# Norm weights multiplied in ahead of the root, a root table loaded ahead, two output tiles' parts in turn, and large ScalarE and VectorE steps taken apart

**Profiler page.** The page is one execution under the profiler, slowest core; times in us unless marked ns, Lnnn a source line. Parts: engine busy times, 40 slices in busy tenths (PEclk is TensorE's granted clock), DMA queues, the critical chain, the costliest instruction groups (busy, mean ns, idle before and its releaser), DMA issues.

```text
span 3713.1 us, 76279 instructions
## 1 busy us (share of the span) xinstructions
PE 3541.2 (95%) x29380; PEld 3457.7 (93%) x29380; DVE 2300.7 (62%) x3322; ACT 1831.9 (49%) x2588; POOL 257.9 (7%) x328
## 2 busy tenths in 40 slices
PE   7989899999999898999898999999989999989998
PEld 7989899999999898888788999999988999989998
DVE  5987666556665535666656665566558558665554
ACT  4664555444444534444435554444445464574443
POOL 2761100000000000000002000000010000000000
PEclk9999999999999999999999999999999999999999
DMA  5555566566656543212135666666655655547664
GB/s 160 161 148 162 145 180 175 168 188 177 177 167 177 153 129 99 64 52 63 52 92 148 180 181 176 194 181 181 175 152 140 171 144 153 160 128 190 187 183 136
DMA packets 1103743, 561.77 MB, mean 151 GB/s; under 512 B 23043, under 2 KB 1101461, under 8 KB 1103525
## 3 DMA queue, kind: packets, MB, share of 16 engines
q1 hardware_dynamic: 1102309, 554.58, 53.1%
q0 software_dynamic: 624, 2.13, 0.2%
q10 hardware_dynamic: 608, 2.23, 0.2%
HBM read 556.77 MB, written 2.10 MB: 151 GB/s over the span
## 4 chain that ended last, share of the span: by engine, by line
issue 92%; POOLq 7%; PE 0%; POOL 0%; DVE 0%; ACT 0%; DMA 0%; DVEq 0%; ACTq 0%
POOLq L824 4%; POOLq L485 1%; POOLq L2472 0%; PE ps L499 0%; DVE arena L530 0%; POOLq L2545 0%; POOLq L2548 0%; PE ps L2446 0%; DVE ps L526 0%; POOLq L488 0%; PE ps L494 0%; POOLq L486 0%; POOL arena L487 0%; ACT L511 0%; POOLq L483 0%
## 5 line engine op out<-in xcount | busy, mean ns | idle before, releaser
L324 DVE TENSOR_TENSOR w_lo<-raw,w_hi 128x1024 fp32r<-128x1024 f32 (+1 forms) x1136 | 1350.5, 1200 | 858.5 <-ACT w_hi L318 851.6
L318 ACT ACTIVATE w_hi<-raw 128x1024 fp32r<-128x1024 f32 (+1 forms) x1136 | 1142.2, 1015 | 608.6 <-PE ps L358 346.4
L356 PE MATMUL ps<-x_hi,w_hi 128*128 128x272 f32 (+1 forms) x2816 | 805.3, 286 | 17.7 <-DVE x_lo L524 17.7
L440 PE MATMUL ps<-x_hi,w_hi 128*128 128x256 f32 (+1 forms) x2640 | 757.9, 287 | 59.0 <-DVE w_lo L324 24.9
L357 PE MATMUL ps<-x_lo,w_hi 128*128 128x272 f32 (+1 forms) x2816 | 804.7, 286 | 0.0
L358 PE MATMUL ps<-x_hi,w_lo 128*128 128x272 f32 (+1 forms) x2816 | 804.6, 286 | 0.0
L441 PE MATMUL ps<-x_lo,w_hi 128*128 128x256 f32 (+1 forms) x2640 | 749.9, 284 | 0.0
L442 PE MATMUL ps<-x_hi,w_lo 128*128 128x256 f32 (+1 forms) x2640 | 749.6, 284 | 0.0
L440 PEld LDWEIGHTS ps<-x_hi,w_hi 128*128 128x128 f32 x2640 | 505.1, 191 | 67.9 <-DVE w_lo L324 27.0
L356 PEld LDWEIGHTS ps<-x_hi,w_hi 128*128 128x128 f32 x2816 | 535.5, 190 | 19.5 <-issue 19.4
L357 PEld LDWEIGHTS ps<-x_lo,w_hi 128*128 128x128 f32 x2816 | 535.6, 190 | 0.0
(11 more groups left out here) (511 smaller groups left out, 4807.3 us busy)
## 6 DMA issues: line engine op xcount, KB each, us to landing
raw<-ffn_w_up SPq DMA_DIRECT2D x352, 512.0 KB, 4.6
raw<-w_in SPq DMA_DIRECT2D x232, 512.0 KB, 3.8
raw<-cd_w_in SPq DMA_DIRECT2D x100, 512.0 KB, 3.8
raw<-ffn_w_down SPq DMA_DIRECT2D x128, 384.0 KB, 3.4
raw<-ab_w_in SPq DMA_DIRECT2D x80, 512.0 KB, 4.5
raw<-ffn_w_down SPq DMA_DIRECT2D x128, 320.0 KB, 3.4
raw<-w_out SPq DMA_DIRECT2D x48, 512.0 KB, 4.0
raw<-ab_w_out SPq DMA_DIRECT2D x32, 512.0 KB, 4.0
```

Of the source, the lines that this page charges most:

```text
L318: nc.scalar.activation(w_hi[:, j % SLOTS, 0:kt], raw[:, j % RING, 0:kt], ACT.Copy).then_inc(rounded, 1)
L324: nc.vector.tensor_tensor(w_lo[:, j % SLOTS, 0:kt], raw[:, j % RING, 0:kt], w_hi[:, j % SLOTS, 0:kt].bitcast(F32), ALU.subtract).then_inc( ...
L356: nc.tensor.matmul(acc, w_hi[:, j % SLOTS, k, 0:w], mh, start=first, stop=False)
L440: nc.tensor.matmul(acc, w_hi[:, j % SLOTS, k, 0:w], mh, start=(k0 + k == 0), stop=False)
```

**Timings so far.**

| what | us |
|---|---|
| median of 3 runs | 3699.12 |
| lowest and highest run | 3692.69 and 3700.07 |
| the profiled execution's own time | 3714.82 |
| span of its profile | 3713.1 |
| TensorE matmuls busy in the span | 3541.2 (95%) |
| VectorE busy | 2300.7 (62%) |
| ScalarE busy | 1831.9 (49%) |

**Task.**

```python
def rmsnorm(x, g):
    y = x32 * lax.rsqrt(jnp.mean(x32 * x32, axis=-1, keepdims=True) + EPS)
    return (y * g.astype(jnp.float32)).astype(x.dtype)
def conv_ffn(h, w_up, dw, w_down):
    u = causal_dwconv(h @ w_up, dw)
    val, gate = u[..., :D_FF], u[..., D_FF:]
    return (jax.nn.silu(gate) * val) @ w_down
...
        hn = rmsnorm(h, norm_mix[i])
...
        h = h + mix.astype(h.dtype)
        h = h + conv_ffn(rmsnorm(h, norm_ffn[i]), ffn_w_up[i], ffn_dw[i], ffn_w_down[i]).astype(h.dtype)
...
        gates = jax.nn.sigmoid(gate_logits.astype(jnp.float32).reshape(bsz, s, N_BRANCH, D_MODEL))
        x = x + jnp.sum(gates * branch_out, axis=2).astype(x.dtype)
    return rmsnorm_2(x, final_norm_w)
```

**Modification.** At the norms after the first, a one-column Sqrt into a scrap column is issued on entering the norm, so that the table is loaded there. At norms 1 to 3 the products with the norm weight (`early`) are made before the root, 11 of the 16 tiles on VectorE and 5 on ScalarE, and the multiplication with the reciprocal root is then one broadcast operation for each group; where the products are split, the groups are of 2, 2, 4, 4 and 4 tiles and no longer four of 4. In the AB projection, the up-projections and the CD projection, the two parts of each of the first two jobs are ordered first, first, second, second (`pairs`): once in AB and CD, in both pairs of jobs of every pass in the up-projections. In the third block more mix tiles (`MIXED` 6) are done branch by branch, the HGRN and RG-LRU steps go by function with both halves at positions of their own, the gate is made with Tanh where it was Sigmoid, and the short convolution's steps in AB are spread over positions.

```diff
 BRANCHES = (2, 0, 1)
-MIXED = 4
+MIXED = 6
 MIX = [(n, u) for n in BRANCHES for u in range(MIXED)] + [(n, u) for u in range(MIXED, DK) for n in BRANCHES]
...
-    def __init__(self, n, jobs):
+    def __init__(self, n, jobs, pairs=0):
         self.n, self.jobs, self.base = n, jobs, 0
         self.parts = [x for u, (kt, _, _) in enumerate(jobs)
                       for x in (((u, 0, kt - kt // 2), (u, kt - kt // 2, kt // 2)) if kt > PART else ((u, 0, kt),))]
+        for v in range(0, 4 * pairs, 4):
+            self.parts[v + 1], self.parts[v + 2] = self.parts[v + 2], self.parts[v + 1]
         self.first = [min(v for v, x in enumerate(self.parts) if x[0] == u) for u in range(len(jobs))]
...
         jobs += [(CW, P, lambda i, half=half, u=u: abo[:, CW * half:CW * (half + 1), P * u:P * (u + 1)]) for u in range(DK)]
-    ph["ab"] = Phase(1, jobs)
+    ph["ab"] = Phase(1, jobs, 1)
     def ffn(layer):
         for f in range(2):
             up = a["ffn_w_up"][layer]
             val, gate = tiles(up, f * FH * P, 2), tiles(up, D_FF + f * FH * P, 2)
-            ph[f"up{layer}{f}"] = Phase(FH // 2, [gate[0], val[0], gate[1], val[1]])
+            ph[f"up{layer}{f}"] = Phase(FH // 2, [gate[0], val[0], gate[1], val[1]], 2)
             down = a["ffn_w_down"][layer].rearrange("(k p) n -> p k n", p=P)
...
         jobs += [(CW, P, lambda i, half=half, u=u: cdo[:, CW * half:CW * (half + 1), P * u:P * (u + 1)]) for u in range(DK)]
-    ph["mid"] = Phase(1, jobs)
+    ph["mid"] = Phase(1, jobs, 1)
     ffn(1)
...
-        def operand(u, k):
-            if ready is not None and u == 0 and k % 4 == 0:
-                pe.wait_ge(ready, k // 4 + 1)
-            return hi[:, k, 0:n_cols], lo[:, k, 0:n_cols]
-
         def body(i):
-            for u, (kt, w, _) in enumerate(p.jobs):
-                bank_free(pe, name, i, u)
-                multiply_job(pe, p, i, u, ps[0:w, bank(name, u), 0:n_cols],
-                             lambda k: operand(u, k), kt, w, True, True)
-        if p.n == 1:
-            body(0)
-        else:
-            with pe.Fori(0, p.n) as i:
-                body(i)
+            for v, (u, k0, n) in enumerate(p.parts):
+                if k0 == 0:
+                    bank_free(pe, name, i, u)
+                j, (kt, w, _) = p.base + v, p.jobs[u]
+                acc = ps[0:w, bank(name, u), 0:n_cols]
+                pe.wait_ge(split, i * len(p.parts) + (j + RING + 1))
+                for k in range(n):
+                    if ready is not None and u == 0 and k0 + k in NORM_FIRST:
+                        pe.wait_ge(ready, NORM_FIRST.index(k0 + k) + 1)
+                    mh, ml = hi[:, k0 + k, 0:n_cols], lo[:, k0 + k, 0:n_cols]
+                    nc.tensor.matmul(acc, w_hi[:, j % SLOTS, k, 0:w], mh, start=(k0 + k == 0), stop=False)
+                    nc.tensor.matmul(acc, w_hi[:, j % SLOTS, k, 0:w], ml, start=False, stop=False)
+                    last = nc.tensor.matmul(acc, w_lo[:, j % SLOTS, k, 0:w], mh, start=False, stop=(k0 + k == kt - 1))
+                last.then_inc(multiplied, 1)
+        with pe.Fori(0, p.n) as i:
+            body(i)
...
-    def norm_scalar(act, n, c0, split_out, behind=None, after=None, hi=x_hi):
+    NORM_FIRST = [0, 2, 4, 8, 12]
+    NORM_GROUPS = [slice(k, end) for k, end in zip(NORM_FIRST, NORM_FIRST[1:] + [DK])]
+    QUARTERS = [slice(4 * g, 4 * g + 4) for g in range(4)]
+    XN_BEFORE = {1: 4, 2: 9, 3: 14, 4: 19, 5: 23, 6: 28}
+    SCALED_BY_ACT = 5
+
+    def norm_scalar(act, n, c0, split_out, behind=None, after=None, hi=x_hi, gain=None):
         w = T - c0
-        for g in range(4) if behind is None else ():
-            t = slice(4 * g, 4 * g + 4)
+        nc.scalar.activation(scrap[:, n:n + 1], eps[:, 0:1], ACT.Sqrt)
+        for g, t in enumerate(QUARTERS) if behind is None else ():
             if after is not None:
-                act.wait_ge(norm_xn, 4 * after + g + 1)
+                act.wait_ge(norm_xn, XN_BEFORE[after] + g + 1)
             nc.scalar.activation(xn[:, t, 0:w], h[:, t, c0:T], ACT.Square).then_inc(norm_sq[n], 1)
+        for k in range(DK - SCALED_BY_ACT, DK) if gain is not None else ():
+            nc.scalar.activation(xn[:, k, 0:w], h[:, k, c0:T], ACT.Copy, scale=gain(k)).then_inc(norm_scaled, 1)
         act.wait_ge(norm_sum, n + 1)
         nc.scalar.activation(ps[:, 3, 0:w], ps[:, 2, 0:w], ACT.Sqrt, bias=eps[:, 0:1], scale=1.0 / D).then_inc(norm_std, 1)
-        for g in range(4) if split_out else ():
-            t = slice(4 * g, 4 * g + 4)
-            act.wait_ge(norm_xn, 4 * n + g + 1)
+        for g, t in enumerate(NORM_GROUPS) if split_out else ():
+            act.wait_ge(norm_xn, XN_BEFORE[n] + g + 1)
             nc.scalar.activation(hi[:, t, 0:w], xn[:, t, 0:w], ACT.Copy).then_inc(norm_hi[n], 1)
-    def norm_vector(dve, n, c0, gain, to=None, hi=x_hi, lo=x_lo):
+    def norm_vector(dve, n, c0, gain, to=None, hi=x_hi, lo=x_lo, early=False):
         w = T - c0
         def low(g):
-            t = slice(4 * g, 4 * g + 4)
+            t = NORM_GROUPS[g]
             dve.wait_ge(norm_hi[n], g + 1)
             nc.vector.tensor_tensor(lo[:, t, 0:w], xn[:, t, 0:w], hi[:, t, 0:w].bitcast(F32), ALU.subtract).then_inc(norm_lo[n], 1)
+        for k in range(DK - SCALED_BY_ACT) if early else ():
+            nc.vector.tensor_scalar(xn[:, k, 0:w], h[:, k, c0:T], gain(k), None, ALU.mult)
         dve.wait_ge(norm_std, n + 1)
         nc.vector.reciprocal(ps[:, 3, 0:w], ps[:, 3, 0:w])
         dve.drain()
-        for g in range(4):
-            for k in range(4 * g, 4 * g + 4):
+        groups = QUARTERS if to is not None else NORM_GROUPS
+        for g, t in enumerate(groups):
+            if early:
+                if t.stop == DK:
+                    dve.wait_ge(norm_scaled, SCALED_BY_ACT * n)
+                rstd = ps[:, 3, 0:w].unsqueeze(1).to_broadcast([P, t.stop - t.start, w])
+                mm = nc.vector.tensor_tensor(xn[:, t, 0:w], xn[:, t, 0:w], rstd, ALU.mult)
+            for k in range(t.start, t.stop) if not early else ():
                 mm = nc.vector.scalar_tensor_tensor(out=xn[:, k, 0:w] if to is None else to(k), in0=h[:, k, c0:T],
...
             dve.drain()
-            low(3)
+            low(len(groups) - 1)
...
+    def short_at(t, step):
+
+        return s_at(t) + ((0.1, 0.1, 0.1, 0.5, 0.6) if t == CW - 1 else (1.1, 1.1, 3.1, 3.6, 5.1))[step]
+
     def ab_scalar(act):
...
             for t in range(CW):
-                yield s_at(t) + 0.5
+                yield short_at(t, SC_K)
                 act.wait_ge(s_made, t + 1)
...
                 for t in range(SC_K):
-                    yield s_at(k) + 0.1
+                    yield short_at(k, t)
                     dve.drain()
...
                 nc.vector.tensor_tensor(ab_sb[:, k], ab_sb[:, k], dst, ALU.mult).then_inc(s_made, 1)
-                yield s_at(k) + 0.6
+                yield short_at(k, SC_K + 1)
                 dve.wait_ge(s_hi_made, k + 1)
...
                 return xm_hi[:, k, 0:CD_W], xm_lo[:, k, 0:CD_W]
-            if u == 0 and k % 4 == 0:
-                pe.wait_ge(norm_lo[2], k // 4 + 1)
+            if u == 0 and k in NORM_FIRST:
+                pe.wait_ge(norm_lo[2], NORM_FIRST.index(k) + 1)
             return xm_hi[:, k, 0:T], xm_lo[:, k, 0:T]
...
     HG_T = order(*[f"x{n}" for n in range(STEPS)])
-    HG_AT = [82 + 2.3 * n for n in range(STEPS + 1)]
+    HG_READY = (76, 78, 80, 82)
+    HG_AT = [86 + 2.3 * n for n in range(STEPS + 1)]
     hh_v, hh_s, hh_t = trio("hh")
...
     l_xc, l_r, l_i, l_h, l_z = slot(9), slot(4), slot(1), slot(3), slot(10)
-    l_u = view(arena, 5 * SLOT, CW // 2, S2)
+    l_u = slot(5)
+    LRU_STEP = [LRU_AT + 6.5 + 1.3 * n for n in range(12)]
     l_lam = view(lam_at, 0, 5, CW)
...
             act.wait_ge(summed, g - 3)
-        nc.scalar.activation(gate[:, g % 4], ps[:, bank("two", u), 0:S2], ACT.Sigmoid).then_inc(drained[bank("two", u)], 1)
+        nc.scalar.activation(gate[:, g % 4], ps[:, bank("two", u), 0:S2], ACT.Tanh, scale=0.5).then_inc(drained[bank("two", u)], 1)
     def branch_vector(dve, u, g):
         x = h[:, MIX[g][1], META:]
         result_ready(dve, ph["two"], 0, u)
         result_out(dve, "two", 0, u - 1)
-        nc.vector.tensor_tensor(gate[:, g % 4], ps[:, bank("two", u), 0:S2], gate[:, g % 4], ALU.mult).then_inc(drained[bank("two", u)], 1)
+        nc.vector.scalar_tensor_tensor(out=gate[:, g % 4], in0=gate[:, g % 4], scalar=1.0, in1=ps[:, bank("two", u), 0:S2],
+                                       op0=ALU.add, op1=ALU.mult).then_inc(drained[bank("two", u)], 1)
         dve.drain()
-        nc.vector.tensor_tensor(x, x, gate[:, g % 4], ALU.add).then_inc(summed, 1)
+        nc.vector.scalar_tensor_tensor(out=x, in0=gate[:, g % 4], scalar=0.5, in1=x, op0=ALU.mult, op1=ALU.add).then_inc(summed, 1)
...
         done = lambda ins: ins.then_inc(hg_s, 1)
-        upto(HG_AT[0] - 6)
+        upto(HG_READY[0])
         act.wait_ge(ssd_v, SSD_V["o_c"])
```

(81 more changed lines are left out.)

**Effect.** Run time stayed within half a per cent, down by 0.38%.

The changed kernel takes 3689.12 us (median; 3662.27 to 3691.38) beside 3698.92 us for the kernel before (3684.87 to 3717.98): ratio 0.9962, interval 0.9948 to 0.9977. It is faster by 9.8 us, a third of the 31 us that were forecast.

What follows compares the result with a forecast made beforehand. TensorE was taken to bound the kernel, so only its holes could be won: 6 (three norms) + 5 (other norms) + 20 (waits inside projections) = 31 us of 3699, predicting 3668 us, range 3643 to 3694.

Steps and rivals of the forecast that it cites:

- The new norms, forecast to give 11 us: Norms: 6 us from three norms with an earlier TensorE restart, together about 5 us from the other norms.
- 20 us together: Inside the projections: about half of TensorE's 25.9 us split-weight and 13.3 us gate-buffer waits to go, 20 us.
- 2 us for each of norms 1 to 3: Three norms: restart 2.6 us earlier, 2 us kept at each because TensorE restarts at reduced clock; 6 us.
- 5 us for the others: Other norms: they lose the table load or get the smaller group, together about 5 us.
- The chain up to the restart: First FFN norm: 1.28 us table load leaves the path, five ScalarE copies eat that, smaller first group restarts TensorE earlier.
- 2.6 forecast: First FFN norm: TensorE restarts near 417.2 instead of 419.80, 2.6 us earlier.
- the granted clock of 0.58: Norm restarts: TensorE restarts at a granted clock of 0.58, so 2 us is kept for each norm.
- two tiles' parts in turn: Norm restarts: alternating parts of two tiles gives TensorE work while the later groups come.
- one part of 24 matmuls in 2.93 us: Mid projection: TensorE issues matmuls without a gap, 2.93 us for a part of 24, so only holes can be won.
- The way to lose that was named: Up-projection: alternating starves it, bank drained within 2.93 us; 0.3 us stalls cost 53 us, giving 3721; slower chance 0.09.

**Why the forecast of 31 us was three times the measured gain.**

**The main cause of the small gain** is that one part of the change took back about half or more of what another brought. The third block's part alone made the kernel 24 us faster. The new norms, forecast to give 11 us, made the changed kernel slower: with their first groups put back from two tiles to four, and nothing else, it took 3672.52 us, ratio 0.9919 (0.9899 to 0.9940), against 0.9962 (0.9948 to 0.9977) and, timed again, 0.9951 (0.9925 to 0.9977) with the groups of two. That is 12 to 16 us.

**What made the kernel faster was the third block.** Its part alone (more mix tiles branch by branch, steps by function, Tanh in the gate) took the kernel from 3701.27 to 3677.05 us, ratio 0.9938 (0.9914 to 0.9961). The forecast gave it and the spread steps of the AB mixer 20 us together, as half of TensorE's 25.9 us of waiting for split weights and 13.3 us for a gate buffer. The size was about right, the composition was not. The gate waits went wholly, and with them the half clock behind them: the granted clock was 0.76 in the 35 us around the two waits and 1.00 in the same place of the changed kernel. Of the weight waits 15.9 us lay ahead of norm 1, where the AB steps were spread, and they rose to 17.4 us; in the third block they fell from 9.0 to 3.2 us. The AB steps weren't run alone. Lost time adds up, over a trace, how much later than 118 ns behind the one before TensorE's matmuls start, wherever that is over 165 ns; by it the third block's part alone is worth 21.8 us.

**The norms were the wrong term; this is the step that failed.** The forecast kept 2 us for each of norms 1 to 3, since TensorE restarts earlier on a smaller group, and 5 us for the others, for which it worked out no path. With the norms' part alone the kernel took 3696.06 us beside 3699.82, ratio 0.9991 (0.9968 to 1.0013), and with all norms put back in the changed kernel it took 3671.21 us, 13.9 us less than the changed kernel timed with it. The chain up to the restart was read rightly: the five copies ahead of the root eat the time of the table load, and TensorE restarts 2.5 us earlier at norm 1 (2.6 forecast). But it restarts on two tiles, stands still for 0.67 us ahead of the third group, and runs at half the clock for 8.2 us where the kernel before did for 3.6. In three traces with the small groups, 240 matmuls later 0.6 or 0.7 us of the 2.5 are left at norm 1, 0 to 0.6 us at norm 2, between -1.4 and 1.2 us at norm 3, and at norms 4 and 5 together between -0.1 and 0.8 of 3.6 to 4.4 us. The forecast discounted for the half clock behind a restart, but not for a longer one; the granted clock of 0.58 that it read is the mean of a window of 4 us, in which the clock was first at 0.50 and then at 1.00. Nor did two tiles' parts in turn give TensorE work that showed in the time: with the parts in their old order the kernel took 3683.00 us beside 3685.07. With groups of four tiles in the changed kernel the clock rose 3.5 us behind a restart at norm 1 that came 1.6 us later. The Trainium skill, on its page "TensorE: Matmul & The Clock Gate", section "What's actually happening", says that "the default state is throttled, and activity releases the throttle"; at norm 1 the trace agrees: the clock is at 0.50 in the windows in which TensorE stops and goes, and rises once it runs on. At norm 3 it rose 3.2 us behind the restart in one trace of the changed kernel and 9.9 us in another, with the same groups of two, so the groups don't settle it alone.

**Why the small groups cost 12 to 16 us is not shown.** Lost time doesn't hold it: 249.8 and 250.2 us in two traces of the changed kernel, 250.4 us with groups of four, 249.9 us with the old norms. What does differ between traces is the pace of TensorE. The forecast went by one part of 24 matmuls in 2.93 us and counted only the holes between parts. In FFN 1, at 272 columns, the pace is the same in both kernels, 2.96 us for a part. At 256 columns, in FFN 2's down-projections and the third block, the same matmul at the same granted clock comes either every 113.4 or every 117.7 ns, and mostly keeps to one for a whole stretch. Two traces of the changed kernel span 3660.5 and 3682.1 us, and the three stretches in which the spacing differs are 21.5 us longer in the second. Such a difference within one program is twice the gain of 9.8 us. It also makes up 21 of the 52.6 us between the profiles before and after; that the other 31 us equal the sum that was forecast is chance, as its terms were others.

So the changed kernel may run at the wide spacing more often than the kernels with groups of four, and that would hide in the median most of the 29.8 us of lost time that the change does take out. This follows by subtraction, and no run shows it: there is one trace for each timing, and the trace with groups of four, its longest execution at 3680.12 us, had the wide spacing in all three stretches too. Nor is it the whole of it. The trace of the changed kernel with the wide spacing in all three stretches took 3683.77 us, and ten of the 17 executions first timed took 3688.92 to 3691.38 us. None of these ten was traced. Their mean granted clock is 0.983 or 0.984, and 0.985 in the seven shorter ones, so more time at half clock is a second reading of what they have beyond the traces. Put into the kernel before by itself, the norms' part with its groups of two showed no such loss (ratio 0.9991), and why the small groups cost time only beside the other parts is open.

**The way to lose that was named**, an up-projection starved because a bank must be drained within one part, did not occur: 3084 matmuls in 380 us against 3083.

**What to carry to other kernels.**

At a stage boundary, ask what clock TensorE will run at behind an earlier restart: a restart on small groups with standstills between them can hand back in half-clock time what it won, and a later one with more to do at once can end level or ahead. Try each part of a change with that part alone put back: here one part's loss hid most of another's gain. Where an engine waits for a buffer that a slow neighbour drains, take that wait apart first; here that was the one part that was shown to gain by itself. And before two profiles are compared, compare the counts of equal matmuls in windows without a gap, or a difference between executions will be read as the work of the change.

**What the hardware showed that was not expected.**

A stream of equal matmuls (128 rows, 256 columns, a weight load before each) has two spacings at the full granted clock, 113.4 and 117.7 ns. Seen finely, at the wide spacing every third weight load takes 192 ns and the others 188; at the narrow one all take 188. The spacing changed mostly behind an interruption (other matmuls, a wait) and then held, in the mix for over 110 parts in a row; between the two traces of the changed kernel the mix differs by 12.4 us. In FFN 1, at 272 columns, one spacing was seen, 123.3 ns; in FFN 2's up-projections, at 258, two that lie close, 120.0 and 120.8 ns. What picks one isn't settled. In the Trainium skill, page "TensorE: Matmul & The Clock Gate", section "Back-to-back issue gap", the gap of a warm matmul taken by itself is N / 2.4 + 2.5 ns, for 256 columns an estimate of 109.2 ns; both measured spacings are above it, and the measurement decides.
